# Moving the transposes of gathered expert tokens from VectorE to TensorE

### What does this kernel compute?

```python
D_MODEL = 1024; N_EXPERTS = 64; TOP_K = 8; D_EXPERT = 256
...
        gates = sigmoid_topk_gates(hb, lw['w_router'], lw['b_router']).astype(hb.dtype)
        a = jnp.einsum('td,edf->tef', hb, lw['w_e_gate'])
        b = jnp.einsum('td,edf->tef', hb, lw['w_e_up'])
        routed = jnp.einsum('tef,efd->td', jax.nn.silu(a) * b * gates[..., None], lw['w_e_down'])
        shared = (jax.nn.silu(hb @ lw['w_sh_gate']) * (hb @ lw['w_sh_up'])) @ lw['w_sh_down']
        return routed + shared
```

### What does the change do?

The token rows are transposed by TensorE, as eight 128x128 transposes against the identity into two PSUM banks (uses "X"), for pair p+1 ahead of `up(p)`; ScalarE copies each bank to `xTs` (128x512). VectorE's 16 transposes of each pair are gone, as is their semaphore. `up` waits for ScalarE's two copies, and the gather into a half of `xs` waits for the TensorE transposes that read it. The banks' rotation grows from ten to twelve uses a pair.

```diff
@@ -65,7 +65,7 @@
           ("ksc0", 1)] + KNOW + [
           ("bg0", 3), ("bg1", 2), ("pv1", 1), ("bg1b", 1), ("otr1", 1), ("uvs", 4)] + BRANCH + [("out", 8), ("rout", 1), ("shgu0", 1), ("routT", 1), ("shup0", 1),
           ("shgu1", 1), ("pos", 1), ("shup1", 1), ("posT", 1), ("gt0", 1), ("shdn0", 4), ("gt1", 1), ("shdn4", 4),
-          ("moe", 10 * (E // 2) - 2), ("fgates", 4), ("fexp", 12 * E)]
+          ("moe", 6 + 12 * (E // 2 - 3) + 11 + 9 + 8), ("fgates", 4), ("fexp", 12 * E)]
 BASE = {}
 _n = 0
 for _s, _c in STAGES:
@@ -91,9 +91,14 @@
 
 
 USE["G", 0], USE["G", 1] = BASE["gt0"], BASE["gt1"]
+_use("X", 0, 0)
+_use("X", 0, 1)
 for _p in range(NPAIR):
     if _p + 2 < NPAIR:
         _use("G", _p + 2)
+    if _p + 1 < NPAIR:
+        _use("X", _p + 1, 0)
+        _use("X", _p + 1, 1)
     for _m in range(4 if _p else 0):
         _use("C", _p - 1, _m)
     _use("T", _p)
@@ -104,17 +109,9 @@
 assert _n == BASE["fgates"]
 
 
-PASS = 10
-
-
 def turn(i, n, per):
 
     return n if i is None else i * (4 * per) + n
-
-
-def lap(i, n):
-
-    return n if i is None else i * PASS + n
 
 
 
@@ -370,7 +367,7 @@
             "asc", "atr", "aout", "amx", "aexp", "anorm", "aPT", "oa", "z", "conv", "vcen", "sqv", "varv", "rsv", "vn", "vntok", "sg", "wsp",
             "merged", "x1", "sq2", "norm2", "var2", "rs2", "h2s", "h2x", "h2", "lsig", "xa", "h2tr", "raw", "gates", "gatesT", "gsel", "gbc", 
             "silu", "act", "yout",
-            "h2tok", "pmax", "pall", "flag", "posT", "pick", "gcol", "xt", "idx", "gu", "silu_s", "act_s", "dn0", "dn1", "y0", "y1",
+            "h2tok", "pmax", "pall", "flag", "posT", "pick", "gcol", "idx", "gu", "silu_s", "act_s", "dn0", "dn1", "y0", "y1",
             "fgates", "turn")}
         d_tok = sem("h2_stored")
         d_x = [sem("tokens_gathered0"), sem("tokens_gathered1")]
@@ -649,8 +646,9 @@
 
                 pool.wait_ge(s["idx"], turn(i, q + 1, 1))
                 if q >= 2:
+                    n = USE["X", q - 2, 1]
+                    pool.wait_ge(full[n % 4], turn(i, n // 4 + 1, 3))
                     pool.wait_ge(s["gcol"], turn(i, q - 1, 1))
-                    pool.wait_ge(s["xt"], turn(i, q - 1, 1))
                 pool.sem_inc(s["turn"], 1)
                 nc.gpsimd.indirect_dma_start(
                     out=xs[:, q % 2, :], out_offset=None, in_=h2rows,
@@ -1196,12 +1194,12 @@
 
 
             def use(n, i):
-                pe.wait_ge(free[n % 4], lap(i, n // 4))
+                pe.wait_ge(free[n % 4], turn(i, n // 4, 3))
                 return bk[n % 4]
 
             def emptied(n, i):
 
-                pe.wait_ge(free[n % 4], lap(i, n // 4 + 1))
+                pe.wait_ge(free[n % 4], turn(i, n // 4 + 1, 3))
 
             def slots(q, i):
 
@@ -1210,8 +1208,19 @@
                 pe.wait_ge(s["pick"], turn(i, q + 1, 1))
                 mm(t[:, 0:NT], pick[:, q % 2, :], posT, True, True).then_inc(full[n % 4], 1)
 
+            def tokens_tr(q, i):
+                pe.wait_ge(d_x[q % 2], turn(i, 16 * (q // 2 + 1), 8))
+                for hf in range(2):
+                    n = USE["X", q, hf]
+                    t = use(n, i)
+                    for k in range(4):
+                        c0 = (4 * hf + k) * P
+                        last = nc.tensor.transpose(t[:, k * P:(k + 1) * P], xs[:, q % 2, c0:c0 + P], ident[:])
+                    last.then_inc(full[n % 4], 1)
+
             def up(p, i):
-                pe.wait_ge(s["xt"], turn(i, p + 1, 1))
+                for hf in range(2):
+                    emptied(USE["X", p, hf], i)
                 gu = []
                 for e in (2 * p, 2 * p + 1):
                     if e == 0:
@@ -1266,6 +1275,8 @@
             def pair(p, i=None):
                 if p + 2 < NPAIR:
                     slots(p + 2, i)
+                if p + 1 < NPAIR:
+                    tokens_tr(p + 1, i)
                 up(p, i)
                 if p:
                     spread(p - 1, i, range(4))
@@ -1281,6 +1292,7 @@
             shared_down(range(0, 4))
             slots(1, None)
             shared_down(range(4, 8))
+            tokens_tr(0, None)
             pair(0)
             with pe.Fori(0, 7) as i:
                 for b in range(4):
@@ -1610,10 +1622,17 @@
 
             def empty(n, i, dst, rows_):
 
-                act.wait_ge(full[n % 4], lap(i, n // 4 + 1))
+                act.wait_ge(full[n % 4], turn(i, n // 4 + 1, 3))
                 nc.scalar.activation(dst, rows_, ACT.Copy).then_inc(free[n % 4], 1)
 
+            def tokens_e(q, i):
+                for hf in range(2):
+                    n = USE["X", q, hf]
+                    empty(n, i, xTs[:, q % 2, 4 * hf:4 * hf + 4, :], bk[n % 4][:].rearrange("p (k c) -> p k c", k=4))
+
             def pair(p, i=None):
+                if p + 1 < NPAIR:
+                    tokens_e(p + 1, i)
                 act.wait_ge(s["gu"], turn(i, p + 1, 1))
                 nc.scalar.activation(silu_s, pA[:, 0:FE], ACT.Silu).then_inc(s["silu_s"], 1)
                 n = USE["T", p]
@@ -1621,6 +1640,7 @@
                 act.wait_ge(s["dn1"], turn(i, p + 1, 1))
                 nc.scalar.activation(yrow[:, 512:], pC[:], ACT.Copy).then_inc(s["y1"], 1)
 
+            tokens_e(0, None)
             pair(0)
             with act.Fori(0, 7) as i:
                 for b in range(4):
@@ -2171,7 +2191,7 @@
             def index(q, i):
 
                 n = USE["G", q]
-                dve.wait_ge(full[n % 4], lap(i, n // 4 + 1))
+                dve.wait_ge(full[n % 4], turn(i, n // 4 + 1, 3))
                 step(V.tensor_scalar(gm[q % 4], bk[n % 4][:, 0:NT], slotn, None, ALU.is_equal))
                 dve.sem_inc(free[n % 4], 1)
                 step(V.scalar_tensor_tensor(out=idw, in0=gm[q % 4], scalar=1.0, in1=toki[:], op0=ALU.mult,
@@ -2189,23 +2209,10 @@
                                            xs[half, q % 2, bass.ds(D + e + x, 1)], None, ALU.mult)
                 last.then_inc(s["gcol"], 1)
 
-            def tokens(q, i, quarters):
-
-                dve.wait_ge(d_x[q % 2], turn(i, 16 * (q // 2 + 1), 8))
-                if q >= 2:
-                    dve.wait_ge(s["gu"], turn(i, q - 1, 1))
-                src = xs[:, q % 2, 0:D].rearrange("p (k j c) -> p j k c", k=DT, j=4)
-                for a in quarters:
-                    for j in range(4):
-                        last = V.transpose(xTs[32 * j:32 * j + 32, q % 2, :, 32 * a:32 * a + 32],
-                                           src[32 * a:32 * a + 32, j])
-                if a == 3:
-                    last.then_inc(s["xt"], 1)
-
             def add(q, i, ms):
                 for m in ms:
                     n = USE["C", q, m]
-                    dve.wait_ge(full[n % 4], lap(i, n // 4 + 1))
+                    dve.wait_ge(full[n % 4], turn(i, n // 4 + 1, 3))
                     V.tensor_tensor(yacc[:, m, :], yacc[:, m, :], bk[n % 4][:, 0:NT], ALU.add).then_inc(free[n % 4], 1)
 
             def scaled(m):
@@ -2227,15 +2234,12 @@
                     pick_experts(p + 3, i)
                 if p + 1 < NPAIR:
                     gate_column(p + 1, i)
-                    tokens(p + 1, i, range(0, 3))
                 dve.wait_ge(s["gcol"], turn(i, p + 1, 1))
                 dve.wait_ge(s["silu_s"], turn(i, p + 1, 1))
                 V.scalar_tensor_tensor(out=act_s, in0=silu_s, scalar=gcol[:, p % 2:p % 2 + 1], in1=pA[:, FE:2 * FE],
                                        op0=ALU.mult, op1=ALU.mult).then_inc(s["act_s"], 1)
                 if p:
                     add(p - 1, i, range(8))
-                if p + 1 < NPAIR:
-                    tokens(p + 1, i, (3,))
                 if p == NPAIR - 1:
                     sums_done(0, 3)
                 dve.wait_ge(s["dn0"], turn(i, p + 1, 1))
@@ -2263,7 +2267,6 @@
                 n = BASE["shdn4"] + b
                 dve.wait_ge(free[n % 4], n // 4 + 1)
             gate_column(0, None)
-            tokens(0, None, range(4))
             pair(0)
             dve.wait_ge(s["pall"], 1)
             V.tensor_scalar(flag[:], pall[:], float(LIMIT), None, ALU.is_ge).then_inc(s["flag"], 1)
```

### What did one profiled run look like?

One profiled execution on the slowest core, in us unless ns is written; L12 is line 12 of the kernel. 1 busy time (PEld: TensorE's weight loads), 2 busy tenths in 40 slices (PEclk: granted clock), 3 DMA queues, 4 the chain that ended last, 5 costly groups with the idle time before them and its releaser, 6 DMA issues.

```text
span 1042.6 us, 14108 instructions
## 1 busy us (share of the span) xinstructions
PE 983.3 (94%) x4542; PEld 553.0 (53%) x4542; DVE 624.6 (60%) x1594; ACT 184.8 (18%) x379; POOL 56.6 (5%) x81
## 2 busy tenths in 40 slices
PE   6999999889999999999869999999999999999997
PEld 2477756444446788878643444443443444443443
DVE  3503212548764010123677988898887888888875
ACT  3311222235435200002401000100000000000000
POOL 0100001000000000000210000000000000000000
PEclk9999999999999999999989999999999999999999
DMA  8994468755536653543446999999999999999992
GB/s 314 417 370 177 169 231 285 177 157 161 162 101 257 250 227 129 202 170 153 166 149 246 416 423 428 425 421 426 425 422 426 424 425 424 424 423 424 422 397 73
DMA packets 53332, 310.69 MB, mean 298 GB/s; under 512 B 8746, under 2 KB 28234, under 8 KB 31778
## 3 DMA queue, kind: packets, MB, share of 16 engines
q1 hardware_dynamic: 46962, 296.13, 71.8%
q0 software_dynamic: 6320, 13.93, 3.8%
HBM read 315.80 MB, written 2.87 MB: 306 GB/s over the span
## 4 chain that ended last, share of the span: by engine, by line
PE 65%; DMA 28%; DVE 3%; issue 2%; SPq 1%; ACT 1%; DVEq 0%; PEldq 0%; ACTq 0%
PE bank L688 44%; DMA ring<-in_w_e_gu 24%; PE pA L688 15%; PE pB L688 2%; PE pC L688 2%; DMA adx<-in_w_ada 1%; DMA ring<-in_w_br 1%; DMA pT<-in_poolT 1%; DVE qT L2200 1%; PE pD L688 1%; SPq L544 1%; PE pA L723 0%; PE pA L931 0%; PE pC L940 0%; DVE xT L2284 0%
## 5 line engine op out<-in xcount | busy, mean ns | idle before, releaser
L688 PE MATMUL pA<-ring,qT 128*64 128x512 f32 x1008 | 229.7, 598 | 15.4 <-DMA ring<-in_w_e_gu 15.4
L2200 DVE STREAM_TRANSPOSE qT<-xs 32x256 f32<-32x256 f32 x512 | 223.2, 436 | 8.2
L688 PE MATMUL bank<-hT,ring 128*128 128x264 f32 (+1 forms) x832 | 191.7, 390 | 1.0 <-PE bank L688 1.0
L688 PEld LDWEIGHTS bank<-hT,ring 128*128 128x128 f32 (+1 forms) x832 | 156.7, 190 | 35.1 <-issue 8.2
L688 PEld LDWEIGHTS pA<-ring,qT 128*64 128x64 f32 x1008 | 76.9, 137 | 140.4 <-issue 131.7
L688 PE MATMUL bank<-pT,vtok 128*128 128x264 f32 x512 | 127.6, 393 | 0.9 <-ACT vtok L1622 0.9
L688 PEld LDWEIGHTS bank<-pT,vtok 128*128 128x128 f32 x512 | 92.2, 190 | 39.4 <-issue 26.9
L2209 DVE TENSOR_TENSOR pT<-pT,bank 128x264 f32<-128x264 f32 x248 | 100.0, 426 | 8.8 <-PE bank L688 7.3
L688 PE MATMUL bank<-wuk,ring 128*128 128x512 f32 x192 | 87.0, 601 | 0.0
L688 PE MATMUL pB<-ring,oaT 128*64 128x512 f32 x252 | 62.0, 605 | 0.0
L688 PE MATMUL pC<-ring,oaT 128*64 128x512 f32 x252 | 60.4, 592 | 0.0
(11 more groups left out here) (316 smaller groups left out, 777.6 us busy)
## 6 DMA issues: line engine op xcount, KB each, us to landing
ring<-in_w_e_gu SPq DMA_DIRECT2D x63, 2048.0 KB, 18.7
ring<-in_w_e_dn SPq DMA_DIRECT2D x63, 1024.0 KB, 18.6
ring<-in_poolT SPq DMA_DIRECT2D x64, 208.0 KB, 2.7
ring<-in_w_ada SPq DMA_DIRECT2D x12, 1024.0 KB, 7.7
ring<-in_w_bg SPq DMA_DIRECT2D x4, 3072.0 KB, 10.1
ring<-in_w_mix SPq DMA_DIRECT2D x5, 2048.0 KB, 9.2
ring<-in_w_ada SPq DMA_DIRECT2D x4, 2048.0 KB, 13.1
ring<-in_poolR SPq DMA_DIRECT2D x56, 128.0 KB, 2.3
```

What stands on the lines that cost most here:

```text
L688: return nc.tensor.matmul(out, lhsT, rhs, start=start, stop=stop)
L2200: last = V.transpose(xTs[32 * j:32 * j + 32, q % 2, :, 32 * a:32 * a + 32], src[32 * a:32 * a + 32, j])
```

### What were the times without the change?

| | before |
|---|---|
| median of 3 runs (lowest, highest) | 1044.29 us (1041.16, 1046.80) |
| the profiled execution's own time | 1044.29 us |
| its span | 1042.6 us |
| PE busy | 983.3 us (94%) |
| DVE busy | 624.6 us (60%) |
| ACT busy | 184.8 us (18%) |
| chain that ended last | PE 65%, DMA 28%, DVE 3% |
| DMA over the span, mean | 298 GB/s |
| DMA, 600 to 1000 us | 422 to 425 GB/s |

### What happened to the run time?

New time over old: 1.0058, so slower.

The changed kernel takes 1048.05 us (median of 20 runs, 1045.4 to 1056.96) against 1042.66 us before (median of 20, 1039.95 to 1048.93). The ratio is 1.0058, 95% interval 1.0042 to 1.0075: 0.6% slower, or some 6 us.

What follows compares the result with a forecast made beforehand. The prediction took TensorE to become the pace-setter, barely above the weights' pace. It summed -7.5 us at the start, +7.9 for nine pairs and +2.9 for 22 to +3.3, giving 1047 us, range 1039 to 1053.

Steps and rivals of the forecast that it cites:

- What bounds: In the routed pairs, TensorE becomes the pace-setter at 15.68 us a pair, barely above the weights' 15.55.
- the slack under the weights' pace: In the 22 pairs paced by gate/up weights, TensorE has 0.75 us of slack in each.
- The start: At pair 0, an earlier first gate/up product and most of the clock loss coming back: -7.5 us together.
- 4.7 us of idle: At pair 0, the first gate/up product begins some 4.7 us sooner, out of TensorE's 7.83 us of idle.
- 2.8 us of products at a lower clock: At the start of pair 0, most of the loss from a granted clock of 0.72 comes back, 2.8 us.
- The term that was too small: Eight token transposes per pair on TensorE's in-order path take 0.88 us, from 0.44 us for four.
- nine pairs: The nine pairs paced by TensorE grow by 0.88 us each: +7.9 us.
- 22 pairs: In the 22 pairs paced by weights, 0.88 us meets a slack of 0.75: +2.9 us.
- The other side: Transposes overlap neighbours, 0.6 us for eight; only nine pairs pay, 5.4 us; with a little more 1040 us; faster: chance 0.22.

### Why was the prediction right, and where a term was too small?

The forecast was a little slower, 1047 us with 1039 to 1053; 1048.05 us was measured. As a difference it was +3.3 us, and +5.4 us was measured. That the times themselves are only 1 us apart is in part luck: the forecast started from 1044.29 us, the median of three runs, and the median of twenty is 1042.66 us. Below, a block is the eight transposes that TensorE does for one pair.

**What bounds.** The prediction said that TensorE would become the pace-setter in every pair, level with or just above the weights' pace. It did, clearly: 15.82 us from one gate/up product to the next, with no wait for weights left, against 14.80 us in the pairs that TensorE paced before and 15.55 in those paced by weights. This is the main cause of the slowdown: from the gate/up product of pair 1 to that of pair 31 it took 473.2 us in place of 460.4, +12.8 us. That the transposes count in full was shown by issuing each of them twice, which cost another 28.6 us for 28.2 us (32 x 0.88) of added TensorE time. That the slack under the weights' pace absorbs them was shown by leaving the odd pairs on VectorE: at a mean pace of 15.31 us the kernel took 1033.2 us, no longer than with pair 0 alone on TensorE (1036.2 us), though it did 15 blocks more. In the traces these 15.3 us of blocks made the stretch from the first to the last gate/up product 0.9 us longer.

**The start.** The prediction gave -7.5 us: 4.7 us of idle ahead of pair 0 and 2.8 us of products at a lower clock. The traces show -5.4 us up to the first gate/up product, and from the first gate/up product to the second 2.9 us less (15.83 us before, 12.93 us with pair 0 alone on TensorE, where no block lies in between): -8.3 us together. With pair 0 alone on TensorE the kernel was 7 us faster than before (ratio 0.9933, 0.9900 to 0.9965). VectorE's sixteen transposes took 7.2 us there with nothing else for TensorE to do; with TensorE and ScalarE, in the kernel with pair 0 alone on them, it was 1.85 us from the first transpose to the first gate/up product. The page "VectorE: DVE Perf Modes" of the Trainium skill, in its rules for kernel authors, sends a 128x128 transpose to TensorE if PSUM is a good destination: the trace agrees for pair 0, where the latency of one tile counts. In the steady pairs the same exchange moved work from an engine with time to spare (VectorE, 60% busy) to the one that sets the pace.

**The term that was too small.** Eight transposes were priced at 0.88 us, from two neighbouring groups of four that start 0.44 us apart. A block costs 1.02 us: the transposes are 0.11 us each, as forecast (doubling them added 0.88 us), but 0.14 us more passes once for a block. Over the late pairs the excess over the weights' pace was so 0.27 us and not 0.13. A second, smaller omission goes the other way: the last two pairs have less ahead of their gate/up product (one has no slot map, the small product that finds the tokens of a pair, and the other neither slot map nor block) and take 15.60 and 14.48 us in place of 15.82. With both mended the sum is -8.3 at the start, +9.2 for nine pairs at 1.02, +5.9 for 22 pairs at 0.27, -1.6 for the last two: +5.2 us, and 5.4 us was measured. The forecast of +3.3 was right in sign and mechanism and 2 us short.

**What the 0.14 us is.** It isn't the four semaphore waits ahead of the gate/up product: with them moved ahead of the transposes the block took 1.02 us as before. The transposes use the full width of TensorE's array (128*128 in the rows), the slot map ahead of them 64 of its rows (64*128) and the gate/up products behind them 64 of its columns (128*64), so a block adds one more change of tile shape to the pair. The page "TensorEngine Tiling (Array Packing)" of the Trainium skill says in its key properties that changing the tiling mode drains TensorE. The trace agrees that such a change takes time, and shows it at two other changes too. In TensorE's timeline of the changed kernel (a row with a count begins with the first of its instructions, and the rows behind dots pick out single ones within it or at its end):

```profile
673.27 1.09 PE L1218 MATMUL bank<-ident,xs 128*128 128x128 f32 x8
...
673.44 0.38 PE L1218 MATMUL bank<-ident,xs 128*128 128x128 f32 x2
...
674.09 0.27 PE L1218 MATMUL bank<-ident,xs 128*128 128x128 f32 x1
674.29 0.64 PE L686 MATMUL pA<-ring,qT 128*64 128x512 f32 x1
```

```profile
526.26 0.39 PE L686 MATMUL bank<-qT,ring 128*128 128x264 f32 x1
526.58 0.28 PE L686 MATMUL bank<-ksq 64*128 64x264 bf16 x1
...
604.11 0.38 PE L1244 MATMUL bank<-ident,oaT 128*128 128x128 f32 x2
604.33 1.95 PE L686 MATMUL bank<-pT,vtok 128*128 128x264 f32 x8
...
605.88 0.39 PE L686 MATMUL bank<-pT,vtok 128*128 128x264 f32 x1
606.20 1.94 PE L686 MATMUL pB<-ring,oaT 128*64 128x512 f32 x8
```

Inside the block the transposes start 0.11 us apart (0.65 us for the six steps from 673.44 to 674.09). The first step takes 0.17 us and the last one, to the gate/up product, 0.20 us: 0.06 and 0.09 us more, together the 0.14 within rounding. The spread products, which take a pair's output back to its tokens and which the change didn't touch, start 0.22 us apart (604.33 to 605.88 in seven steps), and the last of them is 0.32 us ahead of the 64-column down product: 0.1 us more at a change of shape there too. A full-width product of the same size ahead of a slot map (526.26 to 526.58) takes the same 0.32 us. Where two full-width transposes run ahead of a full-width product, nothing is added (604.11 to 604.33, 0.11 us each). So the trace puts the 0.14 us down to the change of tile shape and not to the transposes. A kernel with the block beside other full-width products, which would test it, wasn't tried.

**The other side.** The way to a faster kernel was transposes that overlap with their neighbours, at 0.6 us for eight. They don't: each starts 0.11 us behind the last, and nothing else of TensorE runs under them.

### What carries over to other kernels?

Price a move between engines twice: at the place where the old engine was waited for, and in the steady state, where the new engine's added time counts in full if it sets the pace and only beyond its slack if it doesn't. Here the first was worth -8.3 us and the second +13.8 us (12.8 and the block in pair 0) in one diff, and doing the first alone made the kernel 7 us faster. Where an engine's slack is smaller than a block of work, giving it the block in every second turn can cost next to nothing (0.9 us for 15 blocks here): the mean pace has to stay under that of the other bound. Price a block from its first instruction to the first one behind it, not by the spacing inside it, and look at the tile shapes on both sides: 0.14 of this block's 1.02 us went with them.

### What was unexpected of the hardware?

A DMA busy share of 1.00 doesn't say that DMA bounds. From 600 to 650 us the changed kernel shows a share of 1.00 at 415 GB/s, and it waits for no weights in any pair; the kernel before shows 1.01 at 425 GB/s, and from 691 us on TensorE waits for weights in 21 of the last 22 pairs. With each transpose doubled it is still 0.97 at 394 GB/s. The time from issue to landing of the gate/up loads differs more, 11.4 us against 19.3 from 600 to 1000 us, but it doesn't tell them apart either: with the odd pairs left on VectorE it was 17.3 us, and TensorE waited for weights in three pairs only. What does is whether the engine that uses the loads waits for them.

A change of tile shape on TensorE took some 0.1 us ahead of the first product in the new shape, for float32 products of 264 columns as for transposes of 128, and none was seen between products of one shape.
